# Second block of a two-block transformer kernel: the delta-rule scan and both attentions run in one stage, scan steps dealt out between attention units

## The chip, the cores and the metric

The kernel runs on one core of a Trainium2 chip, as one launch. The metric is the device time of that launch in microseconds (us), given as the median of several runs. The core has a matrix engine (TensorE, PE in the profile, with its weight loads PEld), a vector engine (VectorE, DVE), an activation engine (ScalarE, ACT), GpSimd (POOL), SyncE (SP, which issues the DMAs here), an on-chip memory SBUF of 128 partitions, and PSUM, eight banks of 128 partitions x 512 fp32 values, into which PE writes. Each engine works its own instructions off in the order in which they are issued; semaphores order one engine against another.

## What is computed

`reference` runs a first block (not touched) and then two layers of a second block over 512 tokens of width 1024. In each of the two layers the input is normed and projected to four groups of columns, a mixer works on each group, and the four results, side by side, go through `w_out`:

```python
pa, pb, pc, pd = _split(h @ w_in[l], GROUP_COLS)
ya = _rwkv7_mixer(pa, ...)            # delta-rule scan, then a group norm per head
yb = _diff_attn_mixer(pb, ...)        # softmax(q1 k1) - lam * softmax(q2 k2), heads of 2 x 32
yc = _spatial_gating_mixer(pc, ...)   # u * (w @ layer_norm(v) + b), chunks of 128 tokens
yd = _forgetting_attn_mixer(pd, ...)  # softmax(q k + F_q - F_k), heads of 64
y = jnp.concatenate([ya, yb, yc, yd], axis=-1)
x = x + g1 * (y @ w_out[l])
```

Each mixer has four heads of 64. The scan is cut into 8 chunks of 64 tokens: inside a chunk a triangular system is solved by squarings and merges of 64x64 matrices, and a state of 64x64 a head is handed from chunk to chunk. Then a head's output is normed: `yc = y - mean; y = yc * rsqrt(mean(yc * yc) + eps)`. The differential attention's output has an RMS norm per head.

## The kernel before

`SecondBlock` issues, per layer: `p_a` (projection of the scan's and the attentions' columns), `p_c` (projection of values and gating columns, `LayerTokens`), then the scan (`rw_pe`, `rw_act`, `rw_dve`, `rw_pool`), then the mix (`mix_pe`, `mix_act`, `mix_dve`, `mix_pool`), then `w_out` in 8 chunks (`wo`), then the convolutional FFN. Each method issues the instructions of one engine, in an order written out by hand. `m.mark(engine, name)` numbers an instruction's semaphore increment and `mc.need(engine, name, ...)` makes an engine wait for it.

The scan works on two pairs of heads, `k` = 0 and 1. A step is a `grid` (L1641): 32 matmuls of 64x64 on 64x64, two halves of the partitions by 8 chunks with their passes, that fill one bank. Each `k` has four banks, so all eight are used. The eviction of a bank stands on DVE or ACT; masks and additions of identity on POOL. After the grids `tr_kk ... R` comes the chain over the 8 chunks (L1733 to L1743).

The mix has 16 units: `df` (differential attention) 0 to 7, `fx` (forgetting attention) 8 to 15, by pair of heads `p` and tile `t` of 128 queries, with t + 1 tiles of 128 keys. It runs as a pipeline of 19 iterations: iteration n issues the transposes of unit n - 2, the scores of unit n + 1 and the values of unit n - 3 (L1951 to L1957). A df unit has four score matmuls with K = 32, on the four groups of 32 partitions, in banks 0 to 3; an fx unit two with K = 64 and two forget terms, in two of the banks. DVE reads a score bank, adds the mask and takes the row's extreme (`z`, L2068), ACT takes the exponentials and their sums (L1997), DVE combines a df unit's two (L2047), PE transposes into banks 4 and 5, ACT and DVE copy these (`pt`, L1989, L2074), PE multiplies with the values and spreads the factors into bank 6 (`values`), ACT copies them (`oa`, L1989) and POOL multiplies. Bank 7 holds the gating mix (`mix`), the variances of the group norm of the scan's output Y and of the df output DO together (`mx.var`, L1975), and the spreads x0 to x3 of their roots over the heads (L1983). The root is an ACT `Sqrt` (L2018), which needs another activation table than the exponentials, a DVE reciprocal (L2088) and a product (L2090). The mean of Y is taken at n = 0.

`w_out` then takes 8 chunks, its 8 operand pieces in the order (4, 5, 6, 0, 1, 2, 3, 7), each as three matmuls of high and low parts (L245 to L247); chunks go through `raw` buffers (SP), a high part (ACT, L220) and a low part (POOL, L229). The scan and the mix set the order of work around the change; no planner does.

## Time and profile before

| | us |
|---|---|
| median of 3 runs | 2661.16 (2659.3 to 2662.78) |
| profiled execution, span | 2657.4 |
| layer 0: scan, then mix | 63.15 + 69.78 = 132.93 |
| layer 1: scan, then mix | 63.54 + 70.25 = 133.79 |
| PE busy, share of the span | 97% |
| DVE, ACT, POOL busy | 42%, 39%, 40% |

The stage of a layer is counted from the first matmul of the scan to the first of `w_out`. The profile's timeline lists groups of like instructions with the start of the first, their busy time, and in brackets the idle time of the engine before them and what ended it. Ends of matmuls are modelled, so the price of a group of matmuls is better read from its start to the next start. The table by stretches gives for each engine the busy time in a stretch, and under PEclk the granted clock of PE, where 1.00 is 2.4 GHz and 0.50 is 1.2 GHz.

### The profile page before, as it was taken

What the parts mean: (1) busy time and instruction counts of PE and PEld (TensorE: products, weight loads), DVE (VectorE), ACT (ScalarE), POOL (GpSimd) and SP (SyncE); (2) the same over time, 40 slices, a digit from 0 to 9 for tenths busy, and PEclk for the clock granted to TensorE, in tenths of its full rate; (3) what the DMA queues carried; (4) which work ended last, traced back from release to release, by engine and by line L of the source; (5) the groups of instructions that cost most, each with busy time, mean ns of one, the idle gap of its engine ahead of it and who ended that gap; (6) DMA issues with size and microseconds to landing.
All of it is one profiled execution on the core that took longest, in us unless ns stands there. A gap on an engine that the chain in (4) does not pass through costs nothing.

```text
span 2657.4 us, 39624 instructions
## 1 busy us (share of the span) xinstructions
PE 2572.7 (97%) x16464; PEld 2090.3 (79%) x16464; DVE 1106.8 (42%) x1731; ACT 1025.0 (39%) x1586; POOL 1076.0 (40%) x582
## 2 busy tenths in 40 slices
PE   8999999999998999997999999999999999999999
PEld 6888877788886888885779678888877887788887
DVE  4666141314333666404564633442037555333310
ACT  4223242516333322224523744443244346544421
POOL 3444443344444444443432244444433313344443
PEclk9999999999999999998999899999999999999999
DMA  5555433121232455422210022222332100222222
GB/s 190 191 194 194 146 115 135 65 93 38 91 108 72 182 190 203 161 96 91 85 65 11 2 80 99 99 95 96 100 112 86 50 3 25 80 97 102 94 95 89
DMA packets 78306, 273.94 MB, mean 103 GB/s; under 512 B 8752, under 2 KB 9520, under 8 KB 78000
## 3 DMA queue, kind: packets, MB, share of 16 engines
q1 hardware_dynamic: 78128, 271.40, 29.4%
q8 instruction: 131, 2.15, 0.3%
q14 instruction: 47, 0.39, 0.1%
HBM read 269.27 MB, written 2.10 MB: 102 GB/s over the span
## 4 chain that ended last, share of the span: by engine, by line
PE 93%; DVE 3%; ACT 3%; issue 1%; POOL 0%; DMA 0%; SPq 0%; DVEq 0%; ACTq 0%; POOLq 0%
PE bank L245 25%; PE bank L246 25%; PE bank L247 25%; PE bank L1644 4%; PE bank L1905 3%; PE bank L892 1%; PE bank L894 1%; PE bank L893 1%; PE bank L1928 1%; PE bank L560 1%; PE bank L1497 1%; PE bank L794 1%; PE bank L547 1%; PE bank L531 1%; PE bank L796 1%
## 5 line engine op out<-in xcount | busy, mean ns | idle before, releaser
L229 POOL TENSOR_TENSOR w_lo<-raw,w_hi 128x1024 fp32r<-128x1024 f32 (+2 forms) x406 | 947.5, 2334 | 1293.5 <-PE bank L247 1002.0
L245 PE MATMUL bank<-h_hi,w_hi 128*128 128x512 f32 x2112 | 837.9, 397 | 33.7 <-DVE h_lo L382 16.0
L246 PE MATMUL bank<-h_lo,w_hi 128*128 128x512 f32 x2112 | 827.6, 392 | 0.0
L247 PE MATMUL bank<-h_hi,w_lo 128*128 128x512 f32 x2112 | 827.4, 392 | 0.0
L220 ACT ACTIVATE w_hi<-raw 128x1024 fp32r<-128x1024 f32 x408 | 426.5, 1052 | 528.6 <-PE bank L247 433.5
L245 PEld LDWEIGHTS bank<-h_hi,w_hi 128*128 128x128 f32 x2112 | 399.2, 189 | 140.0 <-issue 45.0
L247 PEld LDWEIGHTS bank<-h_hi,w_lo 128*128 128x128 f32 x2112 | 399.9, 189 | 84.7
L246 PEld LDWEIGHTS bank<-h_lo,w_hi 128*128 128x128 f32 x2112 | 400.5, 190 | 79.5 <-issue 0.5
L245 PE MATMUL bank<-hidden_hi,w_hi 128*128 128x512 f32 x704 | 273.9, 389 | 0.0
L247 PE MATMUL bank<-hidden_hi,w_lo 128*128 128x512 f32 x704 | 273.9, 389 | 0.0
L246 PE MATMUL bank<-hidden_lo,w_hi 128*128 128x512 f32 x704 | 273.9, 389 | 0.0
L1146 DVE SCALAR_TENSOR_TENSOR tmp<-bank,layer_columns,tmp 128x511 f32<-128x511 f32 (+1 forms) x176 | 131.9, 749 | 218.9 <-ACT tmp L1127 215.8
L961 DVE SCALAR_TENSOR_TENSOR ada<-ada,silu_c 128x1024 f32<-128x1024 f32 x96 | 194.5, 2029 | 10.5 <-DMA ada<-in_ada 10.5
L247 PEld LDWEIGHTS bank<-hidden_hi,w_lo 128*128 128x128 f32 x704 | 132.2, 188 | 27.6
L246 PEld LDWEIGHTS bank<-hidden_lo,w_hi 128*128 128x128 f32 x704 | 132.2, 188 | 27.4
L245 PEld LDWEIGHTS bank<-hidden_hi,w_hi 128*128 128x128 f32 x704 | 132.2, 188 | 27.3
L1127 ACT ACTIVATE tmp<-bank,layer_columns 128x512 f32<-128x512 f32 x88 | 68.7, 781 | 160.1 <-PE bank L247 160.1
L1160 DVE SCALAR_TENSOR_TENSOR x<-bank,mod,x 128x512 f32<-128x512 f32 x16 | 12.0, 750 | 218.3 <-PE bank L247 218.3
L1037 ACT ACTIVATE hidden_hi<-tmp 128x512 fp32r<-128x512 f32 x44 | 27.8, 631 | 157.4 <-DVE tmp L1062 157.4
L1074 DVE TENSOR_TENSOR f<-bank,forget_sum 128x512 f32<-128x512 f32 x16 | 11.1, 692 | 184.5 <-PE bank L247 184.5
L1064 DVE TENSOR_TENSOR hidden_lo<-tmp,hidden_hi 128x512 fp32r<-128x512 f32 x44 | 72.0, 1637 | 30.8 <-ACT hidden_hi L1037 30.8
L1034 ACT ACTIVATE tmp<-tmp 128x512 f32<-128x512 f32 x44 | 27.8, 632 | 125.0 <-DVE tmp L1057 125.0
(416 smaller groups left out, 2849.2 us busy)
## 6 DMA issues: line engine op xcount, KB each, us to landing
ada<-in_ada SPq DMA_DIRECT2D x96, 512.0 KB, 3.6
raw<-in_ff_up SPq DMA_DIRECT2D x88, 512.0 KB, 5.6
raw<-in_l.ff_up SPq DMA_DIRECT2D x88, 512.0 KB, 3.2
raw<-in_l_fm SPq DMA_DIRECT2D x36, 512.0 KB, 3.2
raw<-in_ff_down SPq DMA_DIRECT2D x32, 512.0 KB, 4.4
raw<-in_l.ff_down SPq DMA_DIRECT2D x32, 512.0 KB, 3.2
raw<-in_l_wo SPq DMA_DIRECT2D x16, 512.0 KB, 3.2
raw<-in_ff_down SPq DMA_DIRECT2D x16, 384.0 KB, 3.1
```

The source lines that it names most:

```text
L220: act.activation(self.whi[slot][:, :], self.raw[slot][:, :], ACT.Copy).then_inc(self.hi_made, 1)
L229: pool.tensor_tensor(self.wlo[lo][:, 0:kt * P], self.raw[slot][:, 0:kt * P], self.whi[slot][:, 0:kt * P].bitcast(F32), ALU.subtract).then_ ...
L245: pe.matmul(bank[:, :], wh[:, b], hi[:, k, :], start=first, stop=False)
L246: pe.matmul(bank[:, :], wh[:, b], lo[:, k, :], start=False, stop=False)
L247: return pe.matmul(bank[:, :], wl[:, b], hi[:, k, :], start=False, stop=last)
L961: dve.scalar_tensor_tensor(slot, slot, 1.0, mc.silu_c[:, :], ALU.mult, ALU.mult, accum_out=mc.ada_sum[:, j:j + 1]).then_inc(*m.mark("dve", ...
L1034: act.activation(mc.tmp[q][:, :], mc.tmp[q][:, :], ACT.Silu).then_inc(*m.mark("act", f"{nm}.silu{q}"))
L1064: dve.tensor_tensor(mc.al[:, i * 2 + q, :], mc.tmp[2 + q][:, :], mc.ah[:, i * 2 + q, :].bitcast(F32), ALU.subtract).then_inc(*m.mark("dve" ...
L1127: act.activation(mc.tmp[j][:, :], mc.bank[j][:, :], ACT.Identity, scale=self.column("tap2", i * 4 + j), bias=self.column("conv_b", i * 4 + ...
L1146: dve.scalar_tensor_tensor(t[:, back:T], mc.bank[j][:, 0:T - back], self.column(f"tap{2 - back}", i * 4 + j), t[:, back:T], ALU.mult, ALU. ...
L1644: x = pe.matmul(bank(k, i)[a, c * CH:c * CH + CH], left(a, c), right(a, c), start=True, stop=True)
L1905: mm = lambda out, a, b, start=True, stop=True: pe.matmul(out, a, b, start=start, stop=stop)
```

## The change

- The scan's methods become generators: each `yield` ends a step. `SCAN` lists the 63 steps in a new order (the gating mix, the df variance `dvar` and the spreads x2, x3 among them); the chain adds 8 beats. The mix's loop draws `beats(n)` steps in iteration n (4 up to n = 7, then 5): two after the transposes, the rest after the values. All four engines draw at matching places of their own loops. `rw_pool` and `mix_pool` become one hand-ordered method.
- Banks: step i of the scan uses bank i % 3 and waits for the eviction of step i - 3. Scores use banks 3 and 4, transposes 5 and 6, values 7. A df unit's scores run as two pairs, (0, 1) and (2, 3), the second behind the reductions of the first. An fx unit waits for the reductions of the unit before.
- The score rows lie in other buffers (`raw0`, `w_hi0`, `raw2`), which the projection used before, so DVE waits for the low parts of the weights at n = 0 and 2, and SP holds the loads of `w_out` from the third on until the last transposes (`mx.t15.1`). The df units come in the order of tiles 0, 2, 1, 3, 2, 1, 3, 0.
- PE starts the stage with scores and so waits for all evictions of `p_c`. The gating's layer-norm statistics and their root move into `p_c`; its reciprocal and four normalizations stand on DVE at n = 0.
- The group norm is split: the df part (`dvar`, x2, x3) is among the scan's steps, the Y part stands at the end: copies and mean at n = 16, variance at n = 17, x0 and x1 at n = 18. There are two `Sqrt` in the mix instead of one.
- The chain's states of both `k` are added in one DVE instruction.
- `w_out` works its chunks 0 and 1 together, the second four operands behind the first, in the order (4, 5, 6, 2, 3, 7, 0, 1), and uses banks 5, 6, 4, 3.

```diff
+SCAN = ("tr_k0 tr_k1 AT0 A0 AT1 A1 BmT0 BmT1 tr_kk0 tr_kk1 tr_v0 tr_v1 DT0 tr_b0 sqa0.0 sqb0.0 DT1 tr_b1 sqa0.1 sqb0.1 "
+        "CT0 sqa1.0 sqb1.0 suma0.0 CT1 sqa1.1 sqb1.1 suma0.1 BmV0 sqb2.0 suma1.0 BmV1 sqb2.1 suma1.1 suma2.0 suma2.1 "
+        "OT0.0 TT0 OT0.1 TT1 mergea0 merge0.0 mergea1 merge0.1 OT1.0 OT1.1 merge1.0 merge1.1 mix0 GH0.0 GH1.0 GH0.1 GH1.1 "
+        "mix1 PT0 Q0 PT1 Q1 dvar x2 x3 R0 R1").split()
+
+EMPTIED = {"tr_k": ["rw.tok_k"], "AT": ["rw.NT", "rw.AT_raw"], "A": ["rw.N"], "BmT": ["rw.BmT_read"], "tr_kk": ["rw.tok_kk"],
+           "tr_v": ["rw.tok_v"], "DT": ["rw.DT_read"], "tr_b": ["rw.tok_b"], "CT": ["rw.CT_read"], "sqa0.": ["rw.powa0."],
+           "sqb0.": ["rw.powb0."], "sqa1.": ["rw.powa1."], "sqb1.": ["rw.powb1."], "sqb2.": ["rw.powb2."],
+           "suma0.": ["rw.T1."], "suma1.": ["rw.T2."], "suma2.": ["rw.T3."], "BmV": ["rw.bmv"], "OT0.": ["rw.U0."],
+           "TT": ["rw.TT_read"], "mergea": ["rw.T4."], "merge0.": ["rw.TT4."], "OT1.": ["rw.U1."], "merge1.": ["rw.T5."],
+           "mix": ["mx.mixed"], "GH0.": ["rw.gh0."], "GH1.": ["rw.gh1."], "PT": ["rw.PT_read"], "Q": ["rw.Q_read"],
+           "x": ["mx.g"], "dvar": ["mx.rs"], "R": ["rw.R_read"]}
...
+def scan_bank(name):
+    return SCAN.index(name) % 3
+
+
+def beats(n):
+
+    return 4 if n < 8 else 5
...
-        self.units = [(kind, p, t) for kind in ("df", "fx") for p in range(2) for t in (range(NT) if p == 0 else reversed(range(NT)))]
...
+        self.units = [("df", n // 4, t) for n, t in enumerate((0, 2, 1, 3, 2, 1, 3, 0))] + [
+            ("fx", p, t) for p in range(2) for t in (range(NT) if p == 0 else reversed(range(NT)))]
...
-                mc.sp_stream(sp, self.s_o, ins, l)
+                mc.sp_stream(sp, self.s_o, ins, l, each=lambda j: sp.wait_ge(*m.done("mx.t15.1")) if j == 1 else None)
...
+        def free(name):
+            i = SCAN.index(name)
+            if i >= 3:
+                before = SCAN[i - 3]
+                base = before.rstrip("0123")
+                need(*(x + before[len(base):] for x in EMPTIED[base]))
+            return mc.bank[scan_bank(name)]
...
-                for r in range(4):
-                    a = slice(32 * r, 32 * r + 32)
-                    if n:
-                        need(f"mx.z{n - 1}.{r}")
-                    mm(mc.bank[r][:, 0:wd], pj[a, 9 + p, q], pj[a, 7 + p, 0:wd]).then_inc(*m.mark("pe", f"mx.s{n}.{r}"))
...
+            for r in pair:
+                a = slice(32 * r, 32 * r + 32)
+                if r >= 2:
+                    need(f"mx.z{n}.{r - 2}")
+                elif n:
+                    need(f"mx.z{n - 1}.{r + 2}")
+                mm(mc.bank[3 + r % 2][:, 0:wd], pj[a, 9 + p, q], pj[a, 7 + p, 0:wd]).then_inc(*m.mark("pe", f"mx.s{n}.{r}"))
...
-        need("rw.y_raw0")
-        scores(0)
+        need(*self.p_c.done(), "fxp.n0", "fxp.n1", "fxp.n2", "fxp.n3")
+        df_scores(0, (0, 1))
         for n in range(19):
+            if n < 8:
+                df_scores(n, (2, 3))
             if 2 <= n < 18:
                 transposes(n - 2)
-            if n < 15:
-                scores(n + 1)
+            self.go(scan, 2)
+            if n < 7:
+                df_scores(n + 1, (0, 1))
+            elif n < 15:
+                fx_scores(n + 1)
             if n >= 3:
                 values(n - 3)
-            if n == 0:
+            self.go(scan, beats(n) - 2)
+            if n == 16:
+                for k, b in ((0, 1), (1, 2)):
+                    need(f"rw.y_raw{k}", *(("rw.S7",) if k == 0 else ()))
+                    mm(mc.bank[b][:, :], self.b64, self.Y[:, k, :]).then_inc(*m.mark("pe", f"mx.mean{k}"))
+            if n == 17:
+                need("mx.ysq0", "mx.ysq1", "mx.rs")
+                self.variances_pe(pe, (mc.tmp[2], mc.tmp[3]), 0, mc.bank[1], "mx.var")
+            if n == 18:
+                need("mx.yrs")
                 for k in range(2):
-                    need(f"rw.y_raw{k}")
-                    mm(mc.bank[4 + k][:, :], self.b64, self.Y[:, k, :]).then_inc(*m.mark("pe", f"mx.mean{k}"))
-            if n == 1:
-                need("mx.yc0", "mx.yc1")
-            if n == 4:
-                need("sg.v", "sg.w")
-                mix(0)
-            if n == 6:
-                need("mx.mixed0")
-                mix(1)
-            if n == 11:
-                need("mx.mixed1", "mx.ysq1", "mx.dsq1")
-                for i, k in enumerate((2, 3, 0, 1)):
-                    heads = self.sh["head_window"][:, 6 - 2 * i:38 - 2 * i]
-                    for q in range(NT):
-                        x = mm(mc.bank[7][32 * q:32 * q + 32, 0:P], heads, by_time(mc.tmp[k], q), start=i == 0, stop=i == 3)
-                x.then_inc(*m.mark("pe", "mx.var"))
-            if 14 <= n < 18:
-                i = n - 14
-                need(("mx.rs", "mx.g0", "mx.g1", "mx.g2")[i])
-                for q in range(NT):
-                    for par in range(2):
-                        row = mc.ident[:, 32 * q + 2 * i + par:32 * q + 2 * i + par + 1].to_broadcast([P, HD])
-                        x = mm(by_time(mc.bank[7][halves[par], :], q), row, mc.tmp[6][:, 0:P])
-                x.then_inc(*m.mark("pe", f"mx.x{i}"))
-
-    def mix_act(self, act):
+                    self.spread_heads_pe(pe, k, mc.bank[k], mc.tmp[7])
...
+            if n >= 16:
+                _, p, t = U[n - 4]
+                need(f"mx.o{n - 4}")
+                copy(mc.hh[:, 7, t * P:t * P + P], self.OF[:, 1, t * P:t * P + P], f"xhi{n - 4}")
+            if n in (16, 17):
+                need(f"mx.g{n - 14}", "rw.Y1")
+                copy(mc.hh[:, n - 14, :], self.DO[:, n - 16, :], f"dhi{n - 16}")
+            if n == 17:
+                need("mx.var")
+                act.activation(mc.tmp[7][:, 0:P], mc.bank[1][:, 0:P], ACT.Sqrt, bias=self.lamc[:, 15:16]).then_inc(*m.mark("act", "mx.ystd"))
...
+            if n == 0:
+                need("sg.std")
+                dve.reciprocal(self.bn[:, :, 7:8], self.bn[:, :, 0:1]).then_inc(*m.mark("dve", "vector"))
+                own()
+                for i in range(NT):
+                    ts(v[:, i, :], v[:, i, :], self.bn[:, i, 6:7], self.bn[:, i, 7:8], SU, MU).then_inc(*m.mark("dve", f"sg.x{i}"))
...
+            order, lag = (4, 5, 6, 2, 3, 7, 0, 1), 4
+            out = lambda j: mc.bank[(5, 6, 4, 3)[j % 4]]
+            for n in range(KD + lag):
+                if n == 0:
+                    pe.wait_ge(mc.lo_made, self.s_o.number(0, 0, l) + (PRIME + 1))
+                if n == lag:
+                    pe.wait_ge(mc.lo_made, self.s_o.number(0, 1, l) + (PRIME + 1))
+                if n < KD:
+                    mc.need(pe, mixed[order[n]])
+                    x = mc.pe_tile(pe, self.s_o, 0, order[n], out(0), mc.hh, mc.hl, n == 0, n == KD - 1)
+                    if n == KD - 1:
+                        x.then_inc(mc.chunk_done, 1)
+                if n >= lag:
+                    x = mc.pe_tile(pe, self.s_o, 1, order[n - lag], out(1), mc.hh, mc.hl, n == lag, n == KD + lag - 1)
+            x.then_inc(mc.chunk_done, 1)
```

## Rows read from the trace of the kernel before

**Rows 1.** profile page: span, and busy time of the engines.

```profile
span 2657.4 us, 39624 instructions
PE 2572.7 (97%) x16464; PEld 2090.3 (79%) x16464; DVE 1106.8 (42%) x1731; ACT 1025.0 (39%) x1586; POOL 1076.0 (40%) x582
```

**Rows 2.** stretches: bounds, length, busy PE, PEld, DVE, ACT, POOL, PEclk, DMA, GB/s.

```profile
1392.75:1455.90 63.15, 63.13 (x2089) 62.86 (x2088) 30.12 (x60) 17.89 (x30) 18.83 (x19) 1.00 0.04 12
1392.75:1525.68 132.93, 125.75 (x2638) 105.64 (x2637) 76.42 (x219) 69.42 (x186) 36.19 (x52) 0.94 0.02 7
2106.86:2240.65 133.79, 126.04 (x2638) 106.54 (x2637) 76.47 (x219) 69.39 (x186) 36.11 (x52) 0.92 0.02 7
2170.40:2240.65 70.25, 62.80 (x573) 43.84 (x567) 46.34 (x159) 51.68 (x157) 17.27 (x33) 0.85 0.00 1
```

**Rows 3.** timeline of PE in the scan: start, busy, engine, line, out<-in, tile.

```profile
1406.80 1.10 PE L1644 MATMUL bank<-r_dec,a_gate 64*64 64x64 f32 x32
1407.73 1.10 PE L1644 MATMUL bank<-r_dec,k_inv 64*64 64x64 f32 x32
```

**Rows 4.** timeline of PE, two stretches of the mix at full clock.

```profile
1477.62 1.09 PE L1928 MATMUL bank<-matrices,rows 128*128 128x128 f32 x8
1478.64 0.71 PE L1905 MATMUL bank<-projected 32*128 32x256 f32 x8
1479.29 0.88 PE L1905 MATMUL bank<-probs,v 128*64 128x128 f32 x12
1479.99 0.39 PE L1905 MATMUL bank<-matrices,lows 128*64 128x128 f32 x4
1480.31 1.09 PE L1928 MATMUL bank<-matrices,rows 128*128 128x128 f32 x8
...
1493.10 1.13 PE L1905 MATMUL bank<-projected 64*128 64x512 f32 x4
1494.16 0.73 PE L1905 MATMUL bank<-forget_rows,pick 8*128 8x512 f32 x2
```

**Rows 5.** timeline of PE in the mix: idle before, and releaser, in brackets.

```profile
1499.46 1.08 PE L1905 MATMUL bank<-tmp,shared 128*32 128x128 f32 x32 [1.09 <-ACT tmp L2015]
...
1509.72 1.43 PE L1928 MATMUL bank<-matrices,rows 128*128 128x128 f32 x8 [3.07 <-ACT probs L1989]
```

**Rows 6.** stretches of the mix at the lower granted clock.

```profile
1465.90:1476.10 10.20, 10.20 (x41) 4.93 (x41) 8.61 (x27) 7.83 (x26) 1.11 (x3) 0.50 0.01 3
1510.30:1517.10 6.80, 6.80 (x50) 5.80 (x49) 1.21 (x2) 1.59 (x6) 1.37 (x4) 0.50 0.02 4
```

**Rows 7.** timeline of PE at the edge of projection and scan, layer 1.

```profile
2106.53 0.28 PE L893 MATMUL bank<-w_lo,h_hi 128*128 128x256 f32 x1
2106.65 0.28 PE L894 MATMUL bank<-w_hi,h_lo 128*128 128x256 f32 x1
2106.86 1.15 PE L1644 MATMUL bank<-matrices,kk 64*64 64x64 f32 x32
```

**Rows 8.** groups by line and form: count, busy, mean ns, idle before.

```profile
L2068 DVE CUSTOM_DVE_ANT_0 rows<-bank,shared 128x512 f32<-128x512 f32 x12 | 7.7, 687 | 0.1
...
L1997 ACT ACTIVATE rows<-rows,negmax 128x512 f32<-128x512 f32 x12 | 8.5, 710 | 0.8 <-DVE negmax L2068 0.8
...
L1751 ACT ACTIVATE mat_U<-bank 128x512 f32<-128x512 f32 x6 | 3.6, 597 | 11.3 <-PE bank L1644 6.2 <-DVE mat_NT L1841 5.1
...
L1989 ACT ACTIVATE h_hi<-df_out 128x512 fp32r<-128x512 f32 x2 | 1.3, 627 | 0.0
```

**Rows 9.** timeline of ACT and DVE: the group norm's root and what follows.

```profile
1503.99 1.28 ACT L2018 ACT_TABLE_LOAD   x1
...
1505.29 0.37 ACT L2018 ACTIVATE tmp<-bank,lam 128x128 f32<-128x128 f32 x1
...
1505.69 0.95 DVE L2088 RECIPROCAL tmp<-tmp 128x128 f32<-128x128 f32 x1 [3.74 <-ACT tmp L2018]
...
1506.67 0.35 DVE L2090 SCALAR_TENSOR_TENSOR tmp<-bank,lam,tmp 128x128 f32<-128x128 f32 x1
```

More of the change, by code:

```diff
@@ L1716, in rw_pe @@
                 for a in halves:
[L1717 removed]
+                    mm(out[a, here], self.bt[a, k, here], self.GH[a, k, c, CH:P], stop=False)
                 for a in halves:
[L1719 removed]
+                    x = mm(out[a, here], self.kt[a, k, here], self.vt[a, k, here], start=False)
@@ new lines, in spread_heads_pe, with variances_pe @@
+    def spread_heads_pe(self, pe, i, out, rows):
+        m, mc = self.m, self.mc
+        for q in range(NT):
+            for par in range(2):
+                row = mc.ident[:, 32 * q + 2 * i + par:32 * q + 2 * i + par + 1].to_broadcast([P, HD])
+                x = pe.matmul(by_time(out[par * HD:par * HD + HD, :], q), row, rows[:, 0:P], start=True, stop=True)
+        x.then_inc(*m.mark("pe", f"mx.x{i}"))
+    def variances_pe(self, pe, squares, first, out, name):
+        for i, x in enumerate(squares):
+            heads = self.sh["head_window"][:, 6 - 2 * (first + i):38 - 2 * (first + i)]
+            for q in range(NT):
+                x_ = pe.matmul(out[32 * q:32 * q + 32, 0:P], heads, by_time(x, q), start=i == 0, stop=i == 1)
+        x_.then_inc(*self.m.mark("pe", name))
@@ L1825, in rw_dve @@
+        yield
+        for k in both:
+            yield
+        for k in both:
+            yield
+        for c in range(8):
+            yield
+    def rw_dve(self, dve):
+        m, mc = self.m, self.mc
         tt, ts, stt = dve.tensor_tensor, dve.tensor_scalar, dve.scalar_tensor_tensor
@@ L1903, in mix_pe, with go @@
+    def go(self, scan, count):
+        for _ in range(count):
+            next(scan, None)
+    def mix_pe(self, pe, scan):
         m, mc, pj, U = self.m, self.mc, self.pj, self.units
```

782 lines of the change are left out of this document (467 added, 315 removed).

## The prediction, made before the changed kernel was run

> **What bounds the kernel now.** I read the page first: the matrix engine PE is busy 2572.7 of 2657.4 us [rows 1], so the other engines matter only where they make PE wait, and an edit is worth the PE time that it adds or frees. The table by stretches then shows where the stage touched here falls short. Layer 0's stage, from the first scan matmul to the first w_out matmul, lasts 132.93 us and layer 1's 133.79 us, 266.72 together [rows 2]. The scan, 63.15 us of it in layer 0, is dense at full clock: PE 63.13 busy, granted clock 1.00. The mix is not: in layer 1 it takes 70.25 us with PE busy 62.80 and a mean granted clock of 0.85 [rows 2]. So the scan has cover to give and the mix has holes. The timeline gives the price of work without holes. A scan grid of 32 matmuls starts 0.93 us after the one before [rows 3]. In the mix, start to next start, eight transposes take 1.02 us, the four K=32 score matmuls of a df unit of 256 keys 0.65, twelve value matmuls 0.70, the factor matmuls 0.32, an fx unit's two K=64 scores of 512 keys 1.06; its forget terms are 0.73 busy, 0.07 of it under the next matmul, so 0.66 [rows 4].
>
> Summing the mix by these, scaled by columns, 16 units by their widths of 1 to 4 tiles: df scores 5.9, transposes 11.1, fx scores and forget terms 10.0, values and factors 14.4, two means 1.8, gating mix 2.0, variances 1.05, four head spreads 3.9: 50.1. With the scan: 113.25 us of work in a stage of 133.3 (mean of the layers), an excess of 20.1. In layer 0, 132.93 - 125.75 = 7.2 of it is idle PE [rows 2], for instance 3.07 us for a probability copy behind the group norm's root, and 1.09 for a square [rows 5]. At half clock stand 10.20 and 6.80 us [rows 6], which cost up to 17.0 / 2 = 8.5. The remaining 4 or so are matmuls held in PE's queue by banks that VectorE has not read yet.
>
> **The change part by part, per layer.**
> 1. Scan steps between attention units. The waits of the mix get scan grids as cover. If all goes, the whole 20.1 goes. The matmuls themselves are unchanged: 113.25 stays.
> 2. Only two banks are left for scores, so a df unit's four scores run as two pairs, the second after VectorE has read the first. I price a pair by the fx pair of row groups, 1.06 at 512 keys. The four of a df unit at 256 keys took 0.65, more than half of that [rows 4]: four groups go in the time of two. So the df scores double: +5.9. Lower end 0 (PE fills the other row groups from the scan steps between), upper 5.9; I take 5.9, as nothing but waits stands between the pairs of a unit.
> 3. More changes of tile shape. At the edge of the projection the last 128x128 matmul starts 0.12 after its neighbour, the first 64x64 one 0.21 after that [rows 7]: 0.09 for a change. Each of 16 iterations gets two bursts of scan steps, so 32 to 40 changes more: +4.0 with 0.1 each; bounds 2 (half stand where a shape changes anyway) and 6. The Trainium skill, page "TensorEngine Tiling (Array Packing)", section "Tiling Modes", says that switching the tiling mode drains TensorE, which speaks against this change; the row agrees in kind, and by its 0.09 us the drain is a small price. The page gives no figure.
> 4. Head. PE now waits at the stage's start for the last two evictions of the projection (0.60 on ScalarE, priced by the scan's own copy of a bank [rows 8], about as much on VectorE, and two hand-offs), then the second pair waits for the first reduction. Four normalizing operations of the gating stand in VectorE's queue right there, ahead of the first scan eviction, so the scan's first steps wait as well. About 0.9 + 0.9 = +1.8; bounds 0.9 and 3.
> 5. Body. Step i of the scan reuses the bank of step i-3, so it waits for an eviction that stands in the queue of ScalarE or VectorE between exponentials (0.71 at 512 keys) and reductions (0.69) [rows 8]. A df iteration of 4 tiles has on PE 2.12 of scores, 1.02 of transposes, 1.25 of values and factors, 3.72 of scan: 8.1 us; VectorE has four reductions (2.8), two combinations of rows (about 1.5), two scan evictions (1.4) and small ones: 6.2; ScalarE four exponentials (2.8), two scan copies (1.2), probability and product copies (1.5): 5.5. With five scan steps an fx iteration has 8.6 on PE and less on the others. PE stays the fullest engine, so most evictions are covered by the 1.9 us that the two banks between give [rows 3]. Queue order still makes holes: near the end x2 waits for a root, a reciprocal and a product (1.28 + 0.37 + 0.95 + 0.35 = 2.95 us [rows 9], two steps of 0.93 beside it: 1.05), the first chain beat waits for the last eviction (0.95), a merge and an early step 0.35 and 0.5. Sum +2.85; bounds 1 and 8.
> 6. Tail. The Y part of the group norm hangs on the chain's last beat and now stands at the end: two copies (1.2), mean (0.65), two subtractions (1.36), square (0.62, as the cast), variances (0.75), then ScalarE's queue puts two casts of df_out (0.63 each [rows 8]), two short ones of fx_out, a probability and a product copy ahead of the root (about 2.5 together), then the root chain of 2.95 [rows 9]. That is 10.0, and about 10.7 with the hand-offs (an estimate). Beside it PE has only the last units, 5.4. So +5.3, of which some 3.45 in one piece before x0. Bounds 3 and 7. The later chain for Y is hidden, since w_out begins with the operands 4, 5, 6, 2, 3, 7 for two chunks. The Trainium skill, page "ScalarE: Activation LUTs", section "What ACT_TABLE_LOAD costs", adds a drain of about 1380 ns to each load of 1283 ns; by it the tail would be 1.4 longer. Here the root starts right behind its load of 1.28 [rows 9], so the sum goes without it.
> 7. Clock. A 3.07 us idle in this stage [rows 5] was followed by 6.80 us at granted clock 0.50 [rows 6], the lower of the two levels, 1.2 GHz; the 1.09 us one by none. The 3.45 of the tail is of the first kind: half of 3.4 to 6.8 us is lost, 1.7 to 3.4; I take +2.4. Lower bound 0.
> 8. The rest has one answer: statistics of the gating move to VectorE and ScalarE beside the projection where PE is bound; state additions are merged (fewer, on the chain); w_out's later loads are held until the last transposes, but the first two chunks, worked together, cover them; POOL's masks and decays come earlier than they are read. Zero, and one grid of 0.93 [rows 3] at most if a mask comes late.
>
> Sum: 113.25 + 5.9 + 4.0 + 1.8 + 2.85 + 5.3 + 2.4 = 135.5. Two layers 271.0 against 266.72: +4.3 us. On the profiled execution that gives 2657.4 + 4.3 = 2661.7; the median of the runs, 2661.16, stands 3.8 above the span (work outside it, and spread), so the forecast is 2665.4.
>
> **The rivals.** Any stage under 133.3 us wins.
> A, the sum as worked: 2665, or 2657 to 2673 with the middling bounds of 5 to 7.
> B, the holes really close (faster). The scan covers what I count as queue stalls, the tail's root comes earlier because ScalarE is no longer loaded, no idle is long enough to move the clock: 113.25 + 5.9 + 3.0 + 1.0 + 1.0 + 2.5 = 126.6, so 2 x (126.6 - 133.36) = -13.5: 2647.6; with the pairs half covered as well 2641. For it: the scan's own eviction pattern today leaves PE 63.13 of 63.15 busy, and no engine but PE is full. Against it: the scan has eight banks today and gets three.
> C, three banks are too few (clearly slower). Price: ahead of a step's eviction on ScalarE stand two exponentials (1.42) and a copy (0.60), then its own 0.60 [rows 8]: 2.6 us against 1.86 of cover, so up to 0.75 a step, 0.4 taken as the middle. It decides from the point where more than some ten of the 63 steps stand so. With 20 steps the body loses 8 a layer instead of 2.85, so 2 x (135.5 + 5.2 - 133.36) = +14.7: 2676; with holes that drop the clock in the body too (another 3 a layer) 2682.
> D, it does not interleave: the steps' dependencies keep PE in the old order in effect, each burst waiting for the one before. Then the stage is the old one with its holes and the price of switches hidden in them: within 3 us of 2661.
>
> **How the numbers follow.** A 0.42, B 0.33, C 0.20, D 0.05. What a measurement of this kernel can tell from no change is about 0.2%, 5.3 us: 2655.8 to 2666.5. A lies on that border: 0.03 faster, 0.23 same, 0.16 slower. B is faster but for 0.01 of it, C slower, D the same. Faster 0.35, same 0.29, slower 0.36. The range for eight in ten takes in B to its better price and C to its dearer: 2640 to 2680; the likeliest case alone 2657 to 2673.
>
> **What would show it.** Right: stages of 133 to 138 us, with PE idle in one piece of 3 to 4 us before the first Y spread and half clock behind it; df scores in pairs of about 1.06 us at 512 keys; body iterations of 8 to 9 us with PE busy over 95%. B would show as a granted clock of 1.00 from end to end and a stage below 130. C would show idle PE ahead of scan grids, released by ScalarE or VectorE evictions, many times per layer. D would show scan bursts and attention bursts separated by idle. The forecast is wrong if the clock falls somewhere in the body, which no term prices, or if pairs cost less than twice the four.

## The result, and the profile after

The changed kernel took 2668.61 us (median of 10 runs, 2665.69 to 2670.80) against 2660.82 for the kernel before, measured on the same chip: a ratio of 1.0029, 95% interval 1.0020 to 1.0038. It is slower by 0.3%, 7.8 us; forecast were 4.3 more, 2665.4.

The profiled execution has a span of 2667.6 us against 2657.4 [rows 1]. Of these 10.2, 2.6 had already arisen before the second block's last projection began, in code that the change doesn't touch; two executions differ by so much. What the change did is better read from the stage itself and the `w_out` behind it, in both layers: from the end of the last projection matmul to the point in the next norm where PE spreads the norm's root (L325). That is 361.3 us before and 368.3 after, 7.0 more, close to the difference of the medians. The stages alone are 135.86 and 137.04 us, against 132.93 and 133.79 [rows 2]; `w_out` of layer 0 took 48.13 instead of 47.26.

The table by stretches of the changed kernel (bounds, length, busy time of PE, PEld, DVE, ACT, POOL, PEclk, DMA share, GB/s), first the two stages, then two stretches at the lower clock:

```profile
1395.31:1531.17 135.86, 127.10 (x2637) 103.86 (x2636) 73.76 (x205) 68.85 (x184) 39.17 (x53) 0.98 0.05 15
2113.20:2250.24 137.04, 128.37 (x2638) 104.96 (x2637) 73.80 (x204) 68.96 (x184) 39.15 (x53) 0.98 0.04 14
1526.30:1533.10 6.80, 5.54 (x37) 4.82 (x38) 4.58 (x7) 1.25 (x4) 3.63 (x4) 0.50 0.35 117
2116.80:2120.20 3.40, 3.40 (x54) 2.84 (x50) 2.61 (x9) 0.88 (x4) 0.00 (x0) 0.50 0.00 0
```

The mean granted clock of the stage rose from 0.94 and 0.92 to 0.98, as intended: the half-clock stretches of [rows 6] are gone. Of both stages and the `w_out` behind them, 37.5 us stood at half clock before and 13.7 do now: the two stretches above, and 3.4 us at the tail of layer 1. Yet PE is busy longer, 127.1 instead of 125.75, and idle for 8.8 us instead of 7.2. The idle stands in few places. The timeline of PE (start, busy, engine, line, operation, tile; in brackets the idle before and what ended it), at the head, in the body and at the tail of layer 0:

```profile
1396.69 0.49 PE L2089 MATMUL bank<-projected 32*128 32x128 f32 x4 [1.30 <-DVE v L943]
1397.85 0.77 PE L2089 MATMUL bank<-projected 32*128 32x128 f32 x4 [0.67 <-DVE negmax L2238]
1398.55 2.08 PE L1673 MATMUL bank<-matrices,k_to_end 64*64 64x64 f32 x64
...
1415.52 1.73 PE L2089 MATMUL bank<-projected 32*128 32x512 f32 x4 [0.45 <-DVE negmax L2238]
...
1475.59 1.15 PE L1673 MATMUL bank<-mat_TT,mat_U 64*64 64x64 f32 x32 [0.36 <-ACT mat_U L1871]
...
1500.20 1.97 PE L1856 MATMUL bank<-tmp,matrices 128*64 128x128 f32 x32 [1.09 <-DVE tmp L2062]
...
1506.18 0.33 PE L1673 MATMUL bank<-mat_CT,g_and_h 64*64 64x64 f32 x4 [0.84 <-DVE r_new L2070]
...
1522.69 0.64 PE L1863 MATMUL bank<-tmp,shared 128*32 128x128 f32 x16 [0.47 <-ACT tmp L2204]
1523.89 0.44 PE L2089 MATMUL bank<-probs,v 128*64 128x128 f32 x4 [0.56 <-ACT products_and_factors L2161]
1524.13 0.42 PE L2089 MATMUL bank<-matrices,inv 128*64 128x128 f32 x4
1527.57 3.68 PE L1856 MATMUL bank<-tmp,matrices 128*64 128x128 f32 x32 [3.02 <-DVE tmp L2294]
1531.17 0.80 PE L245 MATMUL bank<-h_hi,w_hi 128*128 128x512 f32 x1
```

From 1398.55 to 1522.69 there is 2.74 us of idle in 124: the body is bound by PE. The spreads at 1527.57, which take 1.97 us at full clock (1500.20 shows it), take 3.68 behind the wait of 3.02. The clock fell at 1526.30, while PE still waited. ACT and DVE show what this wait is made of:

```profile
1523.84 0.62 ACT L2161 ACTIVATE h_hi<-df_out 128x512 fp32r<-128x512 f32 x1
1524.48 1.28 ACT L2214 ACT_TABLE_LOAD   x1
1525.77 0.37 ACT L2214 ACTIVATE tmp<-bank,lam 128x128 f32<-128x128 f32 x1
...
1526.17 0.95 DVE L2292 RECIPROCAL tmp<-tmp 128x128 f32<-128x128 f32 x1 [0.86 <-ACT tmp L2214]
1527.16 0.35 DVE L2294 SCALAR_TENSOR_TENSOR tmp<-bank,lam,tmp 128x128 f32<-128x128 f32 x1
```

A cast, the load of a table, root, reciprocal and product stand one behind the other, with the lengths of [rows 9].

### The profile page after: what moved, and what is told of

Its sections match the earlier page's. It is cut to its first block, busy times and chain, and to the rows that moved or that the text cites. A ratio compares the mean times of both kernels' runs of the same rounds, so it can differ in the third digit from the quotient of the medians.

```text
span 2667.6 us, 39648 instructions
## 1 busy us (share of the span) xinstructions
PE 2580.6 (97%) x16464; PEld 2090.1 (78%) x16464; DVE 1107.8 (42%) x1723; ACT 1024.1 (38%) x1582; POOL 1072.7 (40%) x576
## 4 chain that ended last, share of the span: by engine, by line
PE 93%; DVE 3%; ACT 2%; issue 1%; POOL 0%; DMA 0%; SPq 0%; DVEq 0%; ACTq 0%; POOLq 0%
PE bank L245 25%; PE bank L247 25%; PE bank L246 25%; PE bank L1673 5%; PE bank L2089 3%; PE bank L892 1%; PE bank L894 1%; PE bank L893 1%; PE bank L2116 1%; PE bank L560 1%; PE bank L1530 1%; PE bank L794 1%; PE bank L547 1%; PE bank L531 1%; PE bank L796 1%
```

## The experiments

Each edit is on the changed kernel, unless said otherwise. "Stage and w_out" is the sum over both layers from the profiled execution, as above; it leaves out what varies between executions elsewhere, and is 361.3 before and 368.3 for the changed kernel. One thing in it varies with the same code: behind the head of layer 1 the clock fell for 3.4 us in the executions of the changed kernel and of run 3, for 6.8 in those of runs 1, 2 and 6, and not at all in run 4's. In the changed kernel these 3.4 us cost about 1.5: its scores and scan steps took 82.1 us in layer 1 and 80.6 in layer 0. The kernel before was run beside each group, at medians of 2660.4 to 2661.4. The difference of a run's median from the changed kernel's holds to some 3.5 us (95%), so those of runs 1, 2, 4 and 10 are not clear of noise by the medians alone; what is said of them rests on the waits and the clock in their traces. The diffs are excerpts: `...` stands for what is left out, and comments behind `#` explain and are not in the code.

| edit | median, us | ratio to before, interval | stage and w_out, us |
|---|---|---|---|
| 1 first w_out pieces ahead of x0 | 2666.74 | 1.0021 [1.0012, 1.0029] | 366.3 |
| 2 28 idle matmuls in the wait | 2670.75 | 1.0039 [1.0027, 1.0052] | 372.4 |
| 3 13 idle matmuls in the wait | 2663.50 | 1.0010 [1.0001, 1.0019] | 364.2 |
| 4 root first on ACT | 2665.53 | 1.0018 [1.0009, 1.0027] | 363.6 |
| 5 four scan steps moved to the head | 2675.82 | 1.0053 [1.0040, 1.0066] | 375.0 |
| 6 second pair of 128 columns | 2664.28 | 1.0013 [1.0004, 1.0022] | 365.2 |
| 7 one burst an iteration | 2687.30 | 1.0101 [1.0087, 1.0115] | 386.6 |
| 8 scan in one piece, new banks | 2702.13 | 1.0155 [1.0141, 1.0169] | 400.5 |
| 9 chain an iteration earlier | 2674.78 | 1.0051 [1.0038, 1.0065] | 372.4 |
| 10 the same by four steps at the head | 2666.35 | 1.0019 [1.0011, 1.0028] | 366.4 |
| 11 all holes covered | 2646.13 | 0.9943 [0.9930, 0.9957] | 347.8 |
| 12 as 11 with the old head | 2653.00 | 0.9974 [0.9963, 0.9985] | 354.3 |

### What the dealing out brings, and what it needs: runs 8 and 7

```diff
+def first(n):
+
+    return min(2, beats(n))
...
-    return 4 if n < 8 else 5
+    return {0: 48, 10: 4, 11: 3, 12: 3, 13: 5, 14: 5, 15: 3}.get(n, 0)
...
-            self.go(scan, 2)
+            self.go(scan, first(n))
...
+        for n in range(2):      # POOL, ahead of its loop
+            masks(n)
+        for n in range(NT):
+            gating(n)
+        for n in range(2):
+            decays(n)
```

> Edit: the change without its interleaving. The first 48 of the scan's steps run in one piece behind the first unit's scores, with the three banks, the paired scores and all buffers as in the changed kernel, POOL's masks, gating and decays ahead of its loop; the last steps stay between the units from n = 10 on. Theory (the dealing out pays for the banks: it hides the pairs' waits): the pairs' reductions and the switch of banks now stand open in the eight df units, at the dense prices of the kernel before 6 us a layer and its holes of up to 20 us come back, so 20 to 35 us above the changed kernel, about 2690 to 2700. Rival (the dealing out brings nothing, the scan's steps are only moved): within 5 us of the changed kernel.

33.5 us above the changed kernel's median: the theory. Without scan steps between, the pairs' waits stand open and the clock falls over most of the df units. The stretches of 46 scan steps in one piece, of the stage and of its slow part, and a unit in it:

```profile
1403.25:1446.88 43.63, 43.52 (x1475) 43.30 (x1473) 18.30 (x30) 14.36 (x26) 15.16 (x16) 1.00 0.02 4
1397.16:1549.52 152.36, 141.58 (x2637) 112.47 (x2637) 72.58 (x204) 70.10 (x184) 38.83 (x53) 0.87 0.04 13
1450.10:1480.80 30.70, 29.78 (x122) 16.43 (x122) 17.32 (x64) 17.04 (x53) 3.28 (x9) 0.50 0.00 1
```

```profile
1452.08 2.08 PE L2094 MATMUL bank<-projected 32*128 32x512 f32 x4
1455.08 2.68 PE L2094 MATMUL bank<-projected 32*128 32x512 f32 x4 [0.92 <-DVE negmax L2243]
```

The three banks don't slow the scan by itself: 46 steps in one piece take 0.95 us each, where eight banks gave 0.93 [rows 3]. What is lost is lost in the mix, and little of it shows as idle: 10.8 us in layer 0's stage against 8.8, but 41.0 us at half clock against 4.9. How much of the loss is the clock and how much the waits under it is not separated. So the interleaving is worth about 33 us with these banks. It first pays for the banks: the kernel before, with eight banks for the scan and then for the mix, needs 361.3, the new banks with the scan nearly in one piece 400.5.

Run 7 keeps the number of steps and takes one of the two bursts of an iteration away:

```diff
+def first(n):
+
+    return 0
...
-            self.go(scan, 2)                  # behind the transposes
+            self.go(scan, first(n))
...
-            self.go(scan, beats(n) - 2)       # behind the values
+            self.go(scan, beats(n) - first(n))
```

> Edit: all scan steps of an iteration come in one burst, behind the values; none between the transposes and the next scores. Theory (switches of tile shape cost about 0.1 us each, step 3): one change less in each of 16 iterations, 1.6 us a layer, 3 us less than the changed kernel. Rival (the first burst is the cover under which the reductions free the score banks and the copies fill the probabilities; without it PE waits): idle of 0.3 us or more in front of scores or values in most df iterations, and the time rises by 5 us or more, the more where the idle drops the clock.

18.7 us above the changed kernel: the rival. Fewer switches gained nothing that shows, the first burst was cover; what a switch costs is not measured by this run, since the waits hide it. Two waits at the head of layer 0, the one before x2, and the stage:

```profile
1398.48 1.62 PE L2094 MATMUL bank<-projected 32*128 32x384 f32 x4 [1.34 <-DVE negmax L2243]
...
1406.64 1.17 PE L2094 MATMUL bank<-projected 32*128 32x256 f32 x4 [0.77 <-DVE negmax L2243]
...
1506.11 3.68 PE L1861 MATMUL bank<-tmp,matrices 128*64 128x128 f32 x32 [3.18 <-DVE tmp L2067]
```

```profile
1393.74:1539.16 145.42, 131.69 (x2638) 107.78 (x2637) 76.04 (x204) 70.30 (x184) 40.03 (x53) 0.95 0.04 13
```

Idle is 13.7 us instead of 8.8, of which 3.18 before x2, which now stands in one burst with `dvar`, whose root it waits for. The 4.6 us by which PE's busy time is longer are half clock (0.95) and, as far as that does not account for it, waits shorter than the profile separates.

### The body is bound by PE, a pair costs what was priced: run 6

```diff
+                cols = wd if r < 2 else P
-                mm(mc.bank[3 + r % 2][:, 0:wd], pj[a, 9 + p, q], pj[a, 7 + p, 0:wd]).then_inc(*m.mark("pe", f"mx.s{n}.{r}"))
+                mm(mc.bank[3 + r % 2][:, 0:cols], pj[a, 9 + p, q], pj[a, 7 + p, 0:cols]).then_inc(*m.mark("pe", f"mx.s{n}.{r}"))
```

> Edit: the second pair of a df unit's score matmuls computes only its first 128 key columns, whatever the unit's width; the rest of the bank keeps what was there. That part of the computation is left out, to take PE time out of the body with all waits kept. Theory (the body is bound by PE, and a pair of 512 keys costs 1.06 us where one of 128 costs 0.42): per layer 2 x (0.21 + 0.43 + 0.64) = 2.6 us less, 5 us in both. Rival (three banks: the body is bound by evictions, rival C of the prediction): the freed time turns into idle before scan grids or reductions, and the time falls by less than 2 us.

The median is 4.3 lower, stage and w_out 3.1. In this execution the clock stayed low at the head and the tail of layer 1 for 6.8 us each, for 3.4 each in the changed kernel's. In layer 0, where it fell for 6.8 us at the tail in both, the stage is 133.33 instead of 135.86: 2.53 of the 2.6 that were expected for a layer, with 8.9 us of idle instead of 8.8. PE time that is taken from the body comes off the total, and rival C (evictions bind) falls: no wait came in its place.

### The head: run 5

```diff
-        need(*self.p_c.done(), "fxp.n0", "fxp.n1", "fxp.n2", "fxp.n3")
+        need(*self.p_c.done()[:NT])
+        self.go(scan, 2)
+        need(*self.p_c.done()[NT:], "fxp.n0", "fxp.n1", "fxp.n2", "fxp.n3")
         df_scores(0, (0, 1))
+        self.go(scan, 2)
...
-            self.go(scan, 2)
+            self.go(scan, 2 if n else 0)
```

ACT and DVE draw at the matching places, and DVE's normalizations of the gating stand behind the first unit's reductions. So the edit changes two things at once; run 10 has the same two, but keeps the steps that the next iteration loses here.

> Edit: the stage begins with two steps of the scan (on the first four evictions alone) and has its next two between the pairs of the first unit's scores; the four normalizations of the gating stand on DVE behind the first unit's reductions. The sum of steps is the same. Theory (head, step 4): the idle of 1.30 and 0.67 (layer 0) and 1.30 and 0.47 us (layer 1) at the head goes, and the half clock at the head of layer 1 with it (some 1.5 us): 4 to 5 us less than the changed kernel. Rival (the head's waits hide later ones, since the scan's start depends on the queue of DVE anyway): the idle comes back in the next two iterations and the time falls by less than 1.5 us.

7.2 us above the changed kernel: not even the rival went so far. The idle of 1.30 is gone, but the next unit's scores, which lost their cover, wait for the normalizations and reductions, and behind that the clock fell for 10.2 us in layer 0 and 6.8 in layer 1:

```profile
1402.02 1.12 PE L2089 MATMUL bank<-projected 32*128 32x384 f32 x4 [0.58 <-DVE negmax L2242]
1404.22 1.87 PE L2089 MATMUL bank<-projected 32*128 32x384 f32 x4 [1.08 <-DVE negmax L2242]
1406.02 1.97 PE L1673 MATMUL bank<-kk,a_gate 64*64 64x64 f32 x32
```

```profile
1405.00:1415.20 10.20, 10.20 (x139) 7.98 (x136) 5.20 (x15) 3.61 (x11) 0.15 (x1) 0.50 0.01 2
```

A grid that takes 0.98 us to the next start at full clock takes 1.76 here. Run 10 with its full next iteration has none of these waits. Scan steps are cover, and what is moved is missing where it stood.

### The tail and the clock: runs 1 to 4

Run 2 puts 28 idle matmuls ahead of the wait for x0, run 3 13. The trace shows each of them as two matmuls of 0.12 us, so 28 lasted 6.4 us and ran past the wait. The edit of run 3:

```diff
             if n == 18:
+                for _ in range(13):
+                    mm(mc.bank[3][:, 0:P], mc.ident[:, :], mc.ident[:, :])
                 need("mx.yrs")
```

> Edit: 28 matmuls of 128x128 on the identity, into a free bank and read by nobody, stand on PE ahead of the wait for x0, so that PE works for about 3.0 us where it now idles for 3.02; the idle itself is not saved. Theory (clock, step 7): the granted clock stays at 1.00 behind them, and the time falls by what the half clock costs alone, about 2.6 us in layer 0 and 1.5 in layer 1, some 4 us of the span. Rival (the lower clock there has another cause, or the spreads are slow of themselves): the spreads still take 3.4 to 3.6 us instead of 1.94, and the time stays or rises a little.

> Edit: as the run with 28 idle matmuls, with 13; each of them is two passes of 0.115 us, so they last 3.0 us and end where the changed kernel's wait for x0 ends (28 lasted 6.4). Theory (clock): the granted clock stays at 1.00 behind them, the spreads take 1.97 us instead of 3.4 to 3.7, and the time of stage and w_out falls by 1.4 to 2.7 us a layer, some 4 us in all, with the length of the wait unchanged; the median some 3 to 5 us below the changed kernel's. Rival: no change, since the lost clock is paid elsewhere later.

With 28 the clock stayed at 1.00 behind the wait, but the median rose by 2.1, as the matmuls outlasted the wait by 3.4 us a layer. With 13 the wait is as long as before, only filled, and the time fell by 5.1 (stage and w_out by 4.0): 2.6 in layer 0, 1.45 in layer 1. That is the price of the half clock in the tail. PE and the stretch:

```profile
1524.27 3.17 PE L2089 MATMUL bank<-matrices 128*128 128x128 f32 x26
1527.37 1.97 PE L1856 MATMUL bank<-tmp,matrices 128*64 128x128 f32 x32
1529.27 0.50 PE L245 MATMUL bank<-h_hi,w_hi 128*128 128x512 f32 x1
```

```profile
1523.90:1529.27 5.37, 5.37 (x67) 4.91 (x63) 2.87 (x4) 2.79 (x6) 3.64 (x6) 1.00 0.54 212
```

Run 1 fills the wait with useful work:

```diff
-            if n == 18:                       # end of mix_pe: x0 and x1
-                need("mx.yrs")
-                for k in range(2):
-                    self.spread_heads_pe(pe, k, mc.bank[k], mc.tmp[7])
...
+            early, late_ = (4, 5, 6, 2), (3, 7)
+            pieces = [(0, k) for k in early] + ["x"] + [(0, k) for k in late_] + [(1, k) for k in early + late_] + [(0, 0), (1, 0), (0, 1), (1, 1)]
```

> Edit: the first four operand pieces of w_out (4, 5, 6, 2 of chunk 0) stand on PE ahead of the spreads x0 and x1, the second chunk's pieces follow the first chunk's; nothing else. Theory (the tail's idle and the clock fall behind it are lost PE time, as steps 6 and 7 of the prediction say): the 3.02 us idle before x0 goes in both layers, and with it the half clock behind it, which the changed kernel pays with 1.66 and 1.44 us in the spreads and about 1 us in the first w_out tiles of layer 0: 2 x 3.0 + 4.1, so 10 us less than the changed kernel, about 2658 to 2660, level with the kernel before. Rival (the end of the stage is set by the chain root, product, y, low part, not by PE): the idle moves behind, in front of operands 0 and 1, and the time falls by less than 3 us.

A pair (j, k) is chunk j with operand k, "x" the two spreads. Only 1.9 came off by the median, and 2.0 by stage and w_out, where 3.4 us more of half clock at the head of layer 1 go against it. The idle before x0 is down to 0.08, but the first chunk of `w_out` is now done later, and the low part of the third is made only behind it, which stops PE in both layers:

```profile
1541.29 0.50 PE L245 MATMUL bank<-h_hi,w_hi 128*128 128x512 f32 x1 [1.89 <-POOL w_lo L229]
```

So the wait moved, though not to the place that the rival named. In run 4 the root stands ahead of a product copy and of two casts on ACT:

```diff
                     copy(self.probs[n % 2][:, par, 0:wd], mc.bank[5 + par][:, 0:wd], f"pt{n - 2}.{par}")
+            if n == 17:                       # was behind the cast dhi1
+                need("mx.var")
+                act.activation(mc.tmp[7][:, 0:P], mc.bank[1][:, 0:P], ACT.Sqrt, bias=self.lamc[:, 15:16]).then_inc(*m.mark("act", "mx.ystd"))
             self.go(scan, 2)
```

> Edit on the changed kernel: on ScalarE the root of Y's variance stands ahead of the last product copy and of two casts, and VectorE makes the low parts of df_out behind the root's product. Theory (step 6: ScalarE's queue stands between variance and root): the root's table load starts about 1.0 us earlier, at the end of the variance; the idle before x0 shrinks from 3.02 to about 2.0 and the half clock behind it may go or stay: 2 to 6 us less than the changed kernel. Rival (the last values, which now wait for a copy behind the root, are late): no gain.

On DVE the low parts of `df_out` now stand behind the root's product. Idle at the tail fell from 0.56 + 3.02 to 2.23 + 0.35, by 1.0 a layer, and the half-clock stretch of layer 0 from 6.8 to 3.4 us: 3.1 us by the medians, 4.7 in stage and w_out, of which some 1.5 is the head of layer 1, where this execution kept the full clock. The rival's wait, of the last values, is there too (2.23), but it is shorter than what went. ACT's queue was that 1.0 of the wait; the rest is the chain itself.

```profile
1522.58 0.44 PE L2089 MATMUL bank<-probs,v 128*64 128x128 f32 x4 [2.23 <-ACT products_and_factors L2161]
1522.82 0.42 PE L2089 MATMUL bank<-matrices,inv 128*64 128x128 f32 x4
1523.59 3.52 PE L1856 MATMUL bank<-tmp,matrices 128*64 128x128 f32 x32 [0.35 <-DVE tmp L2290]
```

### Covering the holes: runs 9 to 12

Runs 9 and 10 end the chain one iteration earlier, 9 by five steps an iteration from the start, 10 by four steps at the head that later iterations don't lack:

```diff
-    return 4 if n < 8 else 5
+    return (5, 5, 5, 5, 5, 5, 5, 5, 5, 5, 5, 3, 5, 4, 4, 2, 2, 2, 2)[n]     # run 9
+    return (4, 4, 4, 4, 4, 4, 4, 4, 5, 5, 5, 5, 5, 5, 5, 2, 2, 2, 2)[n]     # run 10, and 2 + 2 at the head
...
-            if n == 16:     # mean of Y; variance at 17, spreads at 18
+            if n == 15:     # variance at 16, spreads at 17
```

> Edit: five scan steps an iteration from the start, so that the chain ends with iteration 14 instead of 15, and means, variance and spreads of Y one iteration earlier. No instruction is added or left out. Theory (the tail's 3.02 us idle stands there because only two iterations of attention work are left beside the norm of Y): about 2.5 to 3 us of PE work more stand beside it, the idle shrinks below 1 us, the clock stays at 1.00 behind it: 8 to 10 us less than the changed kernel, about 2659. Rival (the body is not bound by PE; five steps an iteration meet evictions that are late): idle in front of scan steps in the df iterations takes back more than half.

> Edit: as the one before in the norm of Y, but the chain ends an iteration earlier because four scan steps stand at the head: two before the first scores and two between their pairs, the later iterations keep theirs. The gating's normalizations stand behind the first unit's reductions. Theory: beside the tail's gain of 8 to 10 us the head's idle of 2.0 us a layer is filled with steps that no later iteration lacks, so 11 to 14 us less than the changed kernel, about 2655 and below the kernel before. Rival (as measured with four steps moved to the head: the head's waits return behind the normalizations and the clock falls there): no more than the run before, or less.

In both, DVE makes the low parts of `df_out` behind the root's product. Neither gained what was expected; run 9 lost 6.2, run 10 gained 2.3. Nor did the rivals come: run 9 has no idle ahead of scan steps in the df iterations, and run 10's head has no wait and keeps the clock. The shift moved `dvar` against the units, so that x2 follows its root with no attention work between, x0 stands ahead of the last values, and POOL makes the second chunk's low part behind products that come late. In run 9, then in run 10:

```profile
1494.69 1.18 PE L1856 MATMUL bank<-tmp,matrices 128*64 128x128 f32 x12 [3.45 <-DVE tmp L2062]
```

```profile
1493.89 3.68 PE L1856 MATMUL bank<-tmp,matrices 128*64 128x128 f32 x32 [4.15 <-DVE tmp L2062]
...
1522.86 1.97 PE L1856 MATMUL bank<-tmp,matrices 128*64 128x128 f32 x32 [2.45 <-DVE tmp L2295]
...
1530.27 0.50 PE L245 MATMUL bank<-h_hi,w_hi 128*128 128x512 f32 x1 [2.06 <-POOL w_lo L229]
```

The head and the df body of run 10 show no idle over 0.25 us: the steps at the head work as soon as no later iteration lacks them. Run 11 has the head and the earlier norm of run 10 and treats each of the three waits:

```diff
-        "mix1 PT0 Q0 PT1 Q1 dvar x2 x3 R0 R1").split()
+        "mix1 PT0 Q0 PT1 dvar Q1 x2 x3 R0 R1").split()     # and at that place in each engine's generator
...
+            pieces = [(0, 4), (0, 5), "x", (0, 6), (0, 2), (0, 3), (1, 4), (0, 7), (1, 5), (0, 0), (1, 6), (0, 1), (1, 2), (1, 3), (1, 7), (1, 0), (1, 1)]
...
+            if n == 18:                     # POOL, ahead of the last product and the last two low parts
+                mc.pool_stream(pool, self.s_o, l, range(1, 2))
```

> Edit: four scan steps at the head and the norm of Y an iteration earlier, as in the run before; the df variance one step earlier, so that its root has a scan step, scores and values beside it before x2; two w_out pieces ahead of x0 and x1, and these behind the last values; POOL makes the second chunk's low part before the last two products. Theory (every hole found in the traces stands alone, behind one wait, and PE is the bound when all are covered): against the run before, x2's 4.15 us shrinks to 1 or less, x0's 2.45 to 0, the low part's 2.06 to 0, some 7 us a layer, and 2 to 5 us a layer of half clock behind them: 2666 - 14 - 5, about 2645 to 2650, 0.4 to 0.6% below the kernel before. Rival (closing a hole only moves the wait): holes of the same sum appear at other places, ahead of the chain or of operands 0 and 1, and the time stays above 2660.

2646.13 us: 22.5 below the changed kernel and 0.6% below the kernel before (interval 0.4 to 0.7%). The theory holds. One idle of 1.60 is left in a stage, and the clock is at 1.00 through both; in layer 1 it falls behind that idle, in `w_out` (the third line):

```profile
1395.66:1518.63 122.97, 121.34 (x2605) 99.73 (x2605) 69.16 (x200) 68.39 (x181) 34.51 (x49) 1.00 0.03 8
2103.18:2226.16 122.98, 121.35 (x2606) 99.74 (x2605) 69.15 (x200) 68.39 (x181) 34.54 (x49) 1.00 0.03 8
2226.40:2229.80 3.40, 3.40 (x16) 2.35 (x17) 3.33 (x2) 0.44 (x2) 3.40 (x2) 0.50 0.64 252
```

```profile
1518.04 0.44 PE L2092 MATMUL bank<-probs,v 128*64 128x128 f32 x4 [1.60 <-ACT products_and_factors L2163]
1518.28 0.42 PE L2092 MATMUL bank<-matrices,inv 128*64 128x128 f32 x4
1518.63 0.50 PE L245 MATMUL bank<-h_hi,w_hi 128*128 128x512 f32 x1
...
1520.21 1.97 PE L1857 MATMUL bank<-tmp,matrices 128*64 128x128 f32 x32
```

Run 12 gives it the changed kernel's head back (`beats` 5 in the first four iterations):

> Edit: the fastest version so far (2646.13) with the changed kernel's head again: no scan steps ahead of the first scores and between their pairs, the gating's normalizations behind the first pair's reductions; the first four iterations take five steps, so that the chain still ends with iteration 14. Theory (head, step 4 of the prediction): 1.30 and 0.5 to 0.7 us of idle a layer come back, 2 us, and where the clock falls there up to 1.7 us more, so 4 to 7 us above that version, 2650 to 2653. Rival (the head was covered by the order of the later steps, not by these): within 2 us of it.

6.9 us above run 11, at the upper end of what was expected: stages of 125.09 and 127.87 us against 122.97 twice. The idle of 1.30 and 0.5 to 0.7 came back, which costs 2.1 in layer 0; in layer 1 the clock fell behind it for 6.8 us and cost 2.8 more. The head of layer 1, and the stretch behind it:

```profile
2105.09 0.69 PE L2092 MATMUL bank<-projected 32*128 32x128 f32 x4 [0.47 <-DVE negmax L2237]
```

```profile
2106.80:2113.60 6.80, 6.80 (x108) 5.61 (x104) 3.90 (x13) 2.78 (x9) 0.00 (x0) 0.50 0.01 2
```

The head is worth more than its idle.

## Why the prediction was right

The sign, the place and the mechanism came as worked out: the interleaving keeps the clock up and covers the mix's waits, and the price of fewer banks and of the head and tail is a little larger. The sign was no sure thing: the likeliest case had 0.42, and a time clearly above the old one 0.36. By the steps of the prediction, per layer:

- **Sum of the work.** 113.25 + 5.9 + 4.0 = 123.15 was the stage with every wait covered. Run 11 measures it: 122.97, less its idle of 1.60, plus the 1.97 of the two spreads that stand in `w_out` there, is 123.3.
- **Pairs, 5.9.** The df scores take 12.8 us in the changed kernel (start to next start, idle left out), against 5.9 + 5.9 = 11.8 by the prices, and run 6 gives back what its columns cost. What the prediction passed over: the kernel before didn't have its four at once at the dense price either; waits and half clock made them 13.6.
- **Switches, 4.0.** The scan's steps take 67.9 us in layer 0 instead of 63.3, 67.2 in run 11: 3.9 to 4.6 more, at some 40 more changes of shape. In run 8's single piece they cost 0.95 a step, so it is the bursts and not the three banks that cost this. That the change of shape does it is argued from this and from [rows 7]; no run takes out the changes alone. The Trainium skill, page "TensorEngine Tiling (Array Packing)", section "Tiling Modes", says that a change of tiling mode drains TensorE; the trace agrees in kind, at about 0.1 us a change. Run 7 shows why it is the wrong thing to save on: halving the bursts costs 18.7.
- **Head, 1.8.** Idle was 1.97 in layer 0 and 1.77 in layer 1. The fall of the clock behind it in layer 1 was not priced anywhere, since step 7 read from one idle of 1.09 us that short ones leave the clock alone; run 12 prices one of 6.8 us at 2.8, the changed kernel's was 3.4 us long.
- **Body, 2.85.** 0.45 + 0.36 + 1.09 + 0.84 = 2.74, of which x2 and the first beat of the chain stood where they were put. The other two terms, 0.35 and 0.5, had no row behind them; the 0.45 stands ahead of scores and not of a scan step, so that they met is partly luck.
- **Tail, 5.3, of which 3.45 in one piece.** 0.47 + 0.56 + 3.02 = 4.05: over by a quarter, since a cast of each kind and the two copies ran on ACT beside the variance. Run 4 finds 1.0 us of ACT's queue ahead of the root where the sum had 2.5. The root's load of 1.28 starts 0.02 us behind the cast before it, and the root 0.01 behind the load. The drain of about 1380 ns that the Trainium skill, page "ScalarE: Activation LUTs", section "What ACT_TABLE_LOAD costs", adds to a load did not show.
- **Clock, 2.4.** Run 3 measures 2.6 in layer 0 and 1.45 in layer 1.
- **The rest, 0.** The projection ahead of the stage takes 43.8 us in both kernels, `w_out` of layer 1 47.2 instead of 47.3.

The sum of 135.5 met 135.86 in layer 0, but not by its terms alone: the tail was 1.25 too dear, and some 1.7 us stand in no term. These are waits within the groups of matmuls, where the trace shows no idle: the pairs take 12.8 us against 11.8 in run 11, the scan's steps 67.9 against 67.2. The pair of 512 keys at 1415.52, behind its idle of 0.45, is an example: 1.66 us to the next start, 1.06 for the one at 1411.92. That the two nearly cancel is luck. In layer 1 the sum missed 1.5, mostly the clock at the head; and 0.9 us of layer 0's half clock lay in `w_out`, outside the stage. The stages together 1.9 above the sum, and `w_out` 0.8 above before, make the 7.0 us where 4.3 were forecast.

Of the two signs of being wrong that the prediction names, the clock fell outside the tail only at the stage's start in layer 1, and the pairs cost twice the dense price of the four (11.8 in run 11), though less than the 13.6 that the four took with their waits. Rival B, the covered stage (126.6, better price 123), was no misjudgment of the work but of the waits: run 11, which closes them by hand, takes 2646.13 where B had 2647.6. Rival C falls with run 6 and with the 46 steps of run 8, rival D with run 8.

## What to carry to other kernels

Where a bound engine has two kinds of work, dealing one out between the other's waits is worth much (33 us here), but buffers given up for it come first off the gain, and what the new order leaves uncovered at its head and tail decides the sign. Price the dense work apart from the waits, as here 123 us; then go through each wait that is left, find the chain behind it, and ask which of the bound engine's steps can stand beside it without leaving a hole where it came from. Closing one wait alone gained little or lost (runs 1, 9 and 10); closing those that follow from each other gained 22 us.

## What the runs showed of the hardware

The granted clock fell from 1.00 (2.4 GHz) to 0.50 (1.2 GHz) behind short idles, and not alike in equal places. In the changed kernel the head idles 1.30 and 0.67 us in layer 0 and stays at 1.00; in layer 1, after 1.30 and 0.47, it went to 0.50 for 3.4 us. The six executions with this head (the changed kernel, runs 1 to 4 and 6) all kept 1.00 in layer 0, while in layer 1 it fell for 3.4 us in two, for 6.8 in three and not at all in one; why the layers differ stays open. In run 5 it fell behind 0.58 and 1.08, for 10.2 us in layer 0 and 6.8 in layer 1. In run 11 the same idle of 1.60 was followed by the full clock in layer 0 and by 3.4 us at 0.50 in layer 1. Filling an idle with 3 us of useless matmuls gained 4 us (run 3), as the work behind it ran at full clock. In this kernel idles of one to two microseconds amid dense PE work thus cost from about their own length to nearly three times that (run 12: 1.97 us of idle cost 2.1 in layer 0, 1.77 cost 4.9 in layer 1).

The idle matmuls of runs 2 and 3, fp32 and 128x128 on 128 columns, stand in the trace as two matmuls of 0.12 us each (26 for 13), twice what was planned for them.
